# A routed hybrid encoder on one core: three expert rounds ahead of the second gather, and a new order of weight loads

**Trace summary.** One profiled execution on the slowest core, in us unless ns is written; L12 is line 12 of the kernel. 1 busy time (PEld: TensorE's weight loads), 2 busy tenths in 40 slices (PEclk: granted clock), 3 DMA queues, 4 the chain that ended last, 5 costly groups with the idle time before them and its releaser, 6 DMA issues.

```text
span 798.2 us, 13320 instructions
## 1 busy us (share of the span) xinstructions
PE 635.8 (80%) x5089; PEld 414.7 (52%) x5089; DVE 372.2 (47%) x831; ACT 254.9 (32%) x507; POOL 111.3 (14%) x112
## 2 busy tenths in 40 slices
PE   4877789889999463557999998989899982572796
PEld 4656645556654331324788885556666551330465
DVE  6998733664243201203586867437434321201174
ACT  6351144433222110103575746333412210110063
POOL 6696410000000000000206631000000000000000
PEclk9989999999999876869899999999999996876998
DMA  8057684669999999999566788853999999999941
GB/s 283 32 141 224 184 290 174 263 247 390 423 420 420 420 421 422 420 419 396 190 211 212 217 283 312 318 201 116 377 409 420 420 421 420 420 422 418 414 155 53
DMA packets 64250, 247.37 MB, mean 310 GB/s; under 512 B 22244, under 2 KB 23832, under 8 KB 39224
## 3 DMA queue, kind: packets, MB, share of 16 engines
q1 hardware_dynamic: 62152, 243.14, 78.0%
q0 software_dynamic: 2032, 3.35, 1.9%
HBM read 242.85 MB, written 3.06 MB: 308 GB/s over the span
## 4 chain that ended last, share of the span: by engine, by line
PE 51%; DMA 23%; DVE 13%; issue 4%; POOL 3%; SPq 3%; ACT 2%; DVEq 0%; ACTq 0%
PE PS L1847 14%; PE PS L2057 12%; DMA ring<-in_moe_w_up 10%; DMA ring<-in_moe_w_down 8%; PE PS L2080 8%; PE PS L2009 4%; PE PS L2329 4%; PE PS L2090 3%; POOL s5V L727 2%; DMA ring<-in_ple_w_gate 2%; SPq L496 1%; PE PS L1945 1%; POOL s5W L727 1%; PE PS L2112 1%; DMA rows<-rows_d 1%
## 5 line engine op out<-in xcount | busy, mean ns | idle before, releaser
L2080 PE MATMUL PS<-ring,actT 128*32 128x512 f32 (+1 forms) x512 | 94.2, 715 | 92.8 <-DMA ring<-in_moe_w_down 85.4
L2057 PE MATMUL PS<-ring,xw 128*32 128x256 f32 (+1 forms) x1760 | 130.9, 384 | 12.1 <-DMA ring<-in_moe_w_up 6.8
L2057 PEld LDWEIGHTS PS<-ring,xw 128*32 128x32 f32 (+1 forms) x1760 | 88.8, 118 | 56.3 <-issue 27.8
L2080 PEld LDWEIGHTS PS<-ring,actT 128*32 128x32 f32 (+1 forms) x512 | 27.9, 139 | 145.7 <-issue 143.8
L1010 ACT ACTIVATE ohi<-PS 128x512 fp32r<-128x512 f32 x44 | 26.3, 597 | 209.8 <-PE PS L2080 209.8
L1549 DVE TENSOR_TENSOR olo<-PS,ohi 128x512 fp32r<-128x512 f32 x44 | 30.3, 689 | 132.9 <-ACT ohi L1010 132.9
L699 POOL TENSOR_TENSOR rstd<-ms,mhalf 128x2 f32<-128x2 f32 x6 | 4.7, 786 | 597.2 <-DVE ms L1187 591.3
L1541 DVE SCALAR_TENSOR_TENSOR act<-act,wslot,PS 128x256 f32<-128x256 f32 x22 | 10.6, 480 | 128.3 <-ACT act L1002 128.3
L1847 PE MATMUL PS<-ringr,hTh 128*128 128x512 f32 x160 | 63.1, 395 | 0.4 <-DVE hTl L1202 0.4
L1847 PE MATMUL PS<-dwh,hTh 128*128 128x512 f32 x160 | 62.4, 390 | 0.0
L1847 PE MATMUL PS<-dwh,hTl 128*128 128x512 f32 x160 | 62.3, 389 | 0.0
(11 more groups left out here) (362 smaller groups left out, 1010.4 us busy)
## 6 DMA issues: line engine op xcount, KB each, us to landing
ring<-in_moe_w_down SPq DMA_DIRECT2D x64, 1024.0 KB, 13.4
ring<-in_moe_w_up SPq DMA_DIRECT2D x64, 1024.0 KB, 13.4
ring<-in_moe_w_gate SPq DMA_DIRECT2D x62, 1024.0 KB, 13.0
ring<-in_nat_w_qkv SPq DMA_DIRECT2D x6, 2048.0 KB
ring<-in_ple_w_gate SPq DMA_DIRECT2D x4, 2048.0 KB
ring<-in_s_w_out SPq DMA_DIRECT2D x2, 2048.0 KB
ring<-in_nat_w_o SPq DMA_DIRECT2D x2, 2048.0 KB
ring<-in_s_w_in SPq DMA_DIRECT2D x1, 2048.0 KB
```

Of the source, the lines that this page charges most:

```text
L2057: ins = mm(PS[c0:c0 + ct, gu_bank(r), FF * u:FF * u + FF], xw(r)[:, k, c0:c0 + ct], w[:, FF * k:FF * k + FF], start=k == 0, stop=k == KD - 1)
L2080: ins = mm(PS[c0:c0 + ct, 2 + n, :], actT[:, k, c0:c0 + ct], w[:, k, 512 * n:512 * n + 512], start=k == 0, stop=k == 1)
```

**Old kernel.**

| what | before |
|---|---|
| median of three runs | 800.32 us |
| the profiled execution / its span | 799.88 us / 798.2 us |
| TensorE (PE) busy | 635.8 us, 80% |
| VectorE (DVE) / ScalarE (ACT) busy | 372.2 us / 254.9 us |
| mean granted TensorE clock | 0.918 |
| HBM read, mean rate | 242.85 MB, 308 GB/s |
| shares of the chain that ended last | PE 51%, DMA 23%, DVE 13% |

**Reference program.**

```python
for i in range(DEPTH):
    h = _rmsnorm(x, norm_mix[i])
    x = x + (_s5_mixer(h, ...) if i % 2 == 0 else _nat_mixer(h, ...))
    h = _rmsnorm(x, norm_ffn[i])
    x = x + _hier_moe(h, ...)          # top 1 of 4 groups, then top 2 of its 8 experts
    gate = jax.nn.sigmoid(_rmsnorm(x, norm_ple[i]) @ ple_w_gate[i])
    x = x + gate * (p[i] @ ple_w_proj[i])
# _hier_moe, for each expert: act = silu(t @ w_gate) * (t @ w_up) * combine;  y += act @ w_down
```

**Patch.** It changes the order of work in six places. (1) The first three rounds instead of two read the first half of the gather (`LEAD`), and TensorE runs down of round 0 and gate and up of round 2 before the second gather; the evictions of ScalarE and VectorE follow, and the second gather uses other PSUM banks. (2) Seven experts instead of eight have fixed places (`FIXED`), so the gate weight of expert 7 is loaded after the routing rows instead of ahead of them. (3) The load of the PLE projection and its input (1.25 MiB) moves from ahead of the last two experts' gate and up to behind them, and ahead of the last two downs. (4) In layer 0 some expert weights are issued on earlier semaphores. (5) Dummy matmuls are added ahead of the GLU (2 to 4) and at the start of the expert stage (2 to 3), and one is taken out between two parts of the router. (6) In the PLE the last projection goes ahead of the four transposes.

```diff
-FIXED = 8
-LEAD = 2
+FIXED = 7
+LEAD = 3
...
-        GATHER_BANKS = ((1, 2, 3, 5), (4, 5, 7, 3))
+        GATHER_BANKS = ((1, 2, 3, 5), (4, 5, 6, 7))
...
-            sp.wait_ge(S("y_T"), 1)
+            sp.wait_ge(S("T_used"), 1)
             load_gate(0, 0)
...
+            sp.wait_ge(S("y_done"), 2)
             load_gate(0, 2)
...
-                sp.wait_ge(S("gate_done"), NR * i + 1)
-                load_gate(i, EARLY + 1)
                 sp.wait_ge(S("colsT_ready"), i + 1)
...
                     if p < NP:
                         sp.wait_ge(S("gate_done"), NR * i + round_of(2 * p - 6) + 1)
-                        if p == NP - 1:
-                            load(IT["ple"][i][1])
                         for e in (2 * p, 2 * p + 1):
-                            if e > EARLY + 1:
+                            if e != EARLY:
                                 load_gate(i, e)
                         sp.wait_ge(S("gu_done"), NR * i + round_of(2 * p - 6) + 1)
                         load_up(i, 2 * p)
                         load_up(i, 2 * p + 1)
+                    else:
+                        load(IT["ple"][i][1])
                     if p > 3:
                         load_down(i, 2 * p - 2)
...
                 silu(i, 0)
-                for p in range(1, WIDE // 2):
-                    if p > 1:
-                        windows(i, p + 1)
+                windows(i, 2)
+                silu(i, 1)
+                silu(i, 2)
+                flag = overflow_flag(ac, i)
+                for k in range(KD):
+                    gather_evict(i, 1, k)
+                windows(i, 3)
+                out_hi(i, 0)
+                for p in range(3, WIDE // 2):
+                    windows(i, p + 1)
+                    out_hi(i, p - 2)
                     silu(i, p)
...
                 router(i, 0, 1)
-                keep_busy(1, 4)
                 piece_T(1 + 3 * i, 3)
...
-            keep_busy(2, 4)
+            keep_busy(4, 4)
             arrived(pe, IT["w_out"][0])
...
             def moe(i):
-                keep_busy(2)
+                keep_busy(3)
...
                 gate_up(i, 1, 1)
-                pe.wait_ge(S("act_ready"), NR * i + 1)
+                act_transposes(i, 0)
+                down(i, 0, 0)
+                down(i, 0, 1)
+                gate_up(i, 2, 0)
+                gate_up(i, 2, 1)
+                flag = overflow_flag(pe, i)
+                pe.wait_ge(S("act_ready"), NR * i + 2)
                 for k in range(KD):
                     gather(i, 1, k)
+                pe.wait_ge(S("xg_ready"), 2 * KD * (i + 1))
                 last = WIDE // 2 - 1
-                for p in range(1, last + 1):
+                for p in range(1, last):
                     if p > 1:
-                        gate_up(i, p, 0)
-                        gate_up(i, p, 1)
-                        if p == 2:
-                            pe.wait_ge(S("act_ready"), NR * i + 2)
-                        combine(i, p - 2)
-                    act_transposes(i, p - 1)
-                    if p == 1:
-                        pe.wait_ge(S("xg_ready"), 2 * KD * (i + 1))
-                    down(i, p - 1, 0)
-                    down(i, p - 1, 1)
-                flag = overflow_flag(pe, i)
+                        gate_up(i, p + 1, 0)
+                        gate_up(i, p + 1, 1)
+                    combine(i, p - 1)
+                    act_transposes(i, p)
+                    down(i, p, 0)
+                    down(i, p, 1)
...
                 proj(i, 2)
-                piece_T(norm, 0)
-                piece_T(norm, 1)
                 proj(i, 3)
-                piece_T(norm, 2)
-                piece_T(norm, 3)
+                for m in range(4):
+                    piece_T(norm, m)
```

More of the change, by code:

```diff
@@ L1027, in moe @@
                 silu(i, 0)
-                for p in range(1, WIDE // 2):
-                    if p > 1:
-                        windows(i, p + 1)
-                    silu(i, p)
-                    if p == 1:
[L1033 to L1037, removed]
+                windows(i, 2)
[9 more added lines that the diff above has]
+                    out_hi(i, p - 2)
+                    silu(i, p)
+                out_hi(i, WIDE // 2 - 2)
                 out_hi(i, WIDE // 2 - 1)
@@ L1566, in moe @@
                 slot_weights(i, 1)
-                for p in range(1, WIDE // 2):
+                gate(i, 1)
+                actT_evict(i, 0)
+                slot_weights(i, 2)
+                gate(i, 2)
+                flag = overflow_flag(ve, i)
+                ve.wait_ge(S("xg_written"), 2 * KD * (i + 1))
+                select(i, 0)
+                out_lo(i, 0)
+                actT_evict(i, 1)
+                slot_weights(i, 3)
+                select(i, 1)
+                out_lo(i, 1)
+                for p in range(3, WIDE // 2):
                     gate(i, p)
-                    if p == 1:
-                        ve.wait_ge(S("xg_written"), 2 * KD * (i + 1))
                     actT_evict(i, p - 1)
@@ L1574, in moe @@
                     out_lo(i, p - 1)
-                flag = overflow_flag(ve, i)
                 p = WIDE // 2 - 1
@@ L1948, in outputs, with outputs_now @@
                     ins.then_inc(S("y_done"), 1)
-            def outputs_now(b):
+                return ins
+            def outputs_now(b, last=False):
                 pe.wait_ge(S("T0_ready"), max(b + 1, 2))
@@ L1953, in outputs_now @@
                 for d in range(2):
-                    outputs(b, lambda j, b_: us[:, 8 * j + b_, :], lambda g: s5T[d][:, g, :], (b % 4, d) == (0, 0), False)
+                    ins = outputs(b, lambda j, b_: us[:, 8 * j + b_, :], lambda g: s5T[d][:, g, :], (b % 4, d) == (0, 0), False)
+                if last:
+                    ins.then_inc(S("T_used"), 1)
             pe.wait_ge(S("WT_ready"), 16)
@@ L1976, in _ @@
             outputs_now(6)
-            outputs_now(7)
+            outputs_now(7, True)
             for w, n in enumerate((0, 4, 1, 5)):
```

**Effect.** The kernel now needs 0.53% more time.

The changed kernel takes 805.62 us, the median of 13 runs; the kernel before, run beside it, 800.81 us. One of the 13 took 3511.68 us and is left out of what follows: the median of the other twelve is 805.07 us, and the ratio is 1.0053 with a 95% interval of [1.0032, 1.0076]. That is some 4 us slower, where a gain of 2 us was forecast, and outside the range. The profiled execution took 806.0 us, with a span of 804.2 us.

What follows compares the result with a forecast made beforehand. The prediction held that the weight stream sets the pace in both expert stages. Its terms, -1.5 - 3.1 - 0.9 + 4 = -1.5 us and a little more from a steadier clock, gave 798.0 us, range 792.0 to 803.0.

Steps and rivals of the forecast that it cites:

- where the second gather stands: Both expert stages: down of round 1 comes 3 us later, and the weight stream starves about 1 us longer a stage.
- That the stream sets the pace: Both expert stages: once routing is done, weight queues run at about 420 GB/s with hardly a gap; TensorE later waits for weights.
- Expert 7's gate weight behind the routing rows: Both expert stages: rows land some 1.5 us sooner, but 1 MiB, 2.5 us, joins the stream: about 1 us lost a stage.
- The PLE projection's load behind the last gate and up: Ends of expert stages: taking 1.25 MiB from ahead of the last gate and up gains 3.1 us in stage 0, nothing in stage 1.
- The clock at the GLU and ahead of the first gather: GLU: two more dummy matmuls return about 1.5 us of clock; steadier clock ahead of the first gather gives a little more.
- The dummy matmul taken from the router: Router, counted with stage 1: taking out the dummy matmul gives 0.9 us.
- The early loads of layer 0: Layer 0: all six ring slots are full before routing ends, so the new early loads gain nothing.
- The forecast's own way of ending slower: Second gather: TensorE's stall starves the stream 4 us or more in each stage, clock gain absent; about 803 us; slower 0.25.

**Why the prediction was wrong.**

**The main cause: where the second gather stands.** The prediction held that with the second gather between gate and up of round 2 and down of round 1, that down would come 3 us later and the weight stream would starve about 1 us longer in each expert stage. The step was seen and mis-sized. With this order alone put back the kernel took 795.25 us, ratio 0.9924 to the kernel before, against 1.0053 with it: 1.3 points, about 10 us, are due to the order, where 2 us had been put down. (The two traced spans, 804.2 and 793.5 us, differ as much.) In layer 1 the stretch from the issue of the routing rows' write to the first matmul with the PLE gate weights is 224.3 us with the new order and 215.4 us without, in layer 0 219.9 us and 216.5 us.

TensorE's order alone doesn't tell the waits. ScalarE evicts the eight pieces of the gather (3.82 us) and copies two windows before it evicts the output of round 0, and the combine of round 0 waits for that 3.83 us. Ahead of down of round 0, where the second gather used to stand, TensorE is idle for another 2.70 us, until VectorE has copied that down's input. After each wait, in which TensorE ran no matmul, the clock is down: 0.70 granted on average between 565 and 570 us and 0.66 between 585 and 590 us, mixes of its two levels, 1.2 and 2.4 GHz. The Trainium skill ("TensorE: Matmul & The Clock Gate", Part 1) says that the array gets half its clock pulses when it has been idle and all of them when it has been busy; the trace agrees, with matmuls of 0.63 us behind the second wait and 0.40 us later.

So down of round 1 came 37.3 us after the rows' write instead of 32.3 us in the kernel before, 5 us later and not 3; with the order alone put back it came after 28.8 us. SyncE issues in program order, so every load behind this down waited too. In layer 1 the stream was short by 5.4 us, against 2.4 us in the kernel before; with the old order and the rest of the change it had no gap at all.

**That the stream sets the pace** was right, and it is why a stall of TensorE, which had time to catch up (in the kernel before it was busy in 23.4 of the 40 us from 640 us on), cost so much: a gap in a stream that runs at 420 GB/s to the end of the stage isn't made up. Of the 8.9 us that the order costs in layer 1, 5.9 us lie ahead of the end of the last gate and up (199.7 against 193.8 us after the rows' write).

**Expert 7's gate weight behind the routing rows: forecast as a loss of 1 us a stage, a gain in fact.** With the weight put back ahead of the rows, expert 7's fixed place with it, and all else as changed, the kernel took 816.11 us, ratio 1.0185 against 1.0053; with the old gather order it was 0.9964 against 0.9924, a smaller gain, with intervals that overlap. The step counted 1 MiB that joins the stream and allowed the rows 1.5 us. But the rows' small write takes 1.25 us when nothing is ahead of it and 4.09 us behind the megabyte; so, once they are written and read back, VectorE has the rows 4.95 us after the issue in layer 0 and not 8.34 us, in layer 1 5.82 us and not 8.39 us. The gain is 2.6 to 3.4 us and not 1.5 us. The activations wait for the rows, and the loads for what TensorE does with the activations: with the old order the stream was short by 1.5 us in layer 1 with the weight ahead of the rows, and had no gap with it behind. The Trainium skill ("DMA: Bandwidth & Descriptors", "Queues, rings and completion order") says that each DMA engine takes the descriptors of one queue in ring order; the 4.09 us agree, as both transfers are issued by SyncE.

**The PLE projection's load behind the last gate and up: forecast as 3.1 us gained in layer 0 and nothing in layer 1, next to nothing in layer 0 and a loss in layer 1 in fact.** With the load put back alone the kernel took 801.93 us, ratio 1.0004 against 1.0053. With the late load the last gate and up did come earlier, by 4.1 us in layer 0 and 2.8 us in layer 1. But the projection's input now lands behind them and two down weights, and TensorE transposes it and runs two projections ahead of the last down: in layer 1 it waits 2.31 us, and then runs the eight projection matmuls in 6.10 us in place of 3.67 us. From the end of the last gate and up to the first matmul with the PLE gate weights layer 1 took 24.6 us, and 19.2 us with the load put back; in layer 0 it was 23.1 us and 19.2 us, which eats the 4.1 us but for 0.3. The prediction had followed the weights only, and not the load that had been moved.

**The clock at the GLU and ahead of the first gather: forecast as 1.5 us gained and a little more, no gain in fact.** The first 24 matmuls fell from 12.23 us to 10.46 us. But the added dummy matmuls ran at the low clock for the most part themselves, 6.49 us in place of 1.98 us, and held the start of the GLU back by 2.2 us. From the last matmul ahead of the dummies to the end of these 24 it took 16.5 us before and 15.2 to 16.8 us in the six kernels with the added ones. The dummy added at the start of the expert stage did worse: in the changed kernel and two others the granted clock was 0.50 there, so that the three dummies took about 5 us, against 2.82 us in a kernel at full clock, and the rows' write came 1.3 us later after the GLU's end. With a longer idle stretch ahead of the GLU that makes 3.3 us lost in the changed kernel's trace from the transposes of the state-space output to the rows' write (64.3 us against 61.0 us); in two of the six kernels it was nothing.

**The dummy matmul taken from the router: right.** From the first matmul with the PLE gate weights of layer 0 to the rows' write of layer 1 it took 164.9 us before and 163.8 us after, and 164.6 us with all dummy matmuls and early loads put back; 0.9 us had been forecast.

**The early loads of layer 0** were held to gain nothing, and nothing here shows a gain; with them and all dummy matmuls put back the kernel took 810.89 us, but its trace lost 7.2 us at the end of layer 0, where TensorE stood for 5.21 us with no wait that the profile shows, so what they are worth stays open. The last part of the change, the projection ahead of the four transposes, was not put back alone; from the third projection to the first matmul with the gate weights layer 1 took 6.0 us with it and 5.8 us before.

The forecast's own way of ending slower, a stall at the second gather that starves the stream by 4 us or more in each stage while the clock gain stays out, is about what happened (3.6 us in layer 0, 5.4 us in layer 1); it had been given one chance in four. The gain from the late weight behind the rows, forecast as a loss, hid part of it.

**What to carry to other kernels.**

Where weights stream through a ring, judge a reordering by when each slot's last reader runs, and follow that reader's waits through the order of every engine in turn: here ScalarE's order of work, not TensorE's, put 3.8 us in front of a down projection, and the stream ran dry. A small transfer that much depends on belongs ahead of a large one on the same queue, and a load that is moved back must still land before its first reader. A bundle of changes may hide good ones: this change without its gather order measured 0.8% faster than the kernel before, though in the one trace of the kernel before TensorE stood idle for 3.28 us at the end of layer 0, for a reason that wasn't found and that the other kernel's trace doesn't have, which may be part of it.

**What the runs showed of the hardware.**

- In layer 0 the write of the routing rows took 1.25 to 1.26 us with nothing ahead of it on SyncE's queue and 4.05 to 4.19 us behind a 1 MiB load.
- Dummy matmuls placed to keep the clock up ran at the low level themselves for a good part: eight instructions in 4.99 to 6.60 us in six kernels, at a mean granted clock of 0.73 to 0.54. The idle time that they were put into had been 2.37 us.
- In three of eight kernels TensorE stood for 3.28 to 5.21 us ahead of the last two projections of layer 0, waiting for nothing that the profile shows, while two of the three have the same program order there as kernels without the hole. What causes it wasn't found. A smaller hole between the transposes of the state-space output was 1.5 to 2.5 us in the six kernels with the earlier loads and 0.6 to 0.7 us in the two without, which fits loads in flight at that moment (226 to 301 GB/s against 22 GB/s in the kernel before); it wasn't tried by itself.
